# Order of the first loads, float32 ones-matmuls for three norms, and one early table load in a hybrid decoder layer

### What does this kernel compute?

```python
h = rmsnorm(x, g_mix_pre)
a_val, a_gate, q, k, v, f_logit = split(h @ w_in)          # 1024 -> 2568 columns
conv_out = silu(layernorm(causal_depthwise_conv(a_val * sigmoid(a_gate))))
attn = forgetting_attention(q, k, v, log_sigmoid(f_logit + b))   # 8 heads of 64, causal
mix = concat([conv_out, attn]) @ w_out
x = x + rmsnorm(mix, g_mix_post)                           # sums "m"
h = rmsnorm(x, g_ffn_pre)                                  # sums "x"
y = (silu(h @ w_gate) * (h @ w_up)) @ w_down               # w: 1024 x 2816 x 1024
x = x + rmsnorm(y, g_ffn_post)                             # sums "y"
```

### What was edited?

Five edits. (1) wk is issued once the first half of x0 has landed, and chunk 1 waits for wk, chunk 2 for chunk 1. (2) wv is loaded in two halves, each waited for separately. (3) wq is issued after the fourth scaling of chunk 1 instead of after chunk 0's last, and wg after the last V tile of chunk 1 has been drained instead of after the last scaling of chunk 1. (4) For three norms (m and x of the first own chunk, y of the last one) the last addition and the split are dropped: one float32 ones-matmul takes the partial sum of seven squares, a second one the eighth square. (5) A tiny logarithm on ScalarE after the last tanh.

```diff
 x_piece: dependencies of the load of x(i, g)
+        ([("wk",)] if i == 1 else [("x", 1, 3)] if i == 2 else []) + [("hs", b, 2 * g), ("hs", b, 2 * g + 1)]
 p_stream:
         P.dma("pool", ("wf",), "wf", 32768)
-        P.dma("pool", ("wk",), "wk", 1048576)
         for g in range(8):
             P.dma("sp", ("x0", g), ("xs0", g // 2), 131072, batch=2)
+        P.dma("pool", ("wk",), "wk", 1048576, [("x0", 3)])
-        P.dma("pool", ("wv",), "wv", 1048576, [("x0", 3)])
+        for g in range(2):
+            P.dma("pool", ("wv", g), ("wv", g), 524288, [("x0", 3)], half=True)
 p_kv:
-        if i == 0:
-            P.dma("pool", ("wq",), "wq", 1048576, [("hs", 0, 7)])
         if i == 1:
-            P.dma("pool", ("wg",), "wg", 2097152, [("hs", 1, 7)])
+            P.dma("pool", ("wq",), "wq", 1048576, [("hs", 1, 3)])
+            (behind the third K tile of chunk 2:)
+            if hp == 2 and i == 2:
+                P.dma("pool", ("wg",), "wg", 2097152, [("vev", 1, 3)])
+    short = lambda nm, j: j == (NOWN - 1 if nm == "y" else 0)
+    def sum_mm(nm, j, ss):
+        if not short(nm, j):
+            return group((nm + "st", j), 2, lambda ks: [(nm + "s", j)], stream="n", slot=None)
+        ...
+        return group((nm + "st", j), 2, lambda ks: [(nm + "a", j, 6) if ks[0] == 0 else (nm + "q", j, 7)], cost=1.0, step=1, stream="n", slot=last_sq[nm])
 A2, A3, N2:
-        b = yield from group(("mst", j), 2, lambda ks: [("ms", j)], stream="n")
+        b = yield from sum_mm("m", j, ss_)
 tensor engine:
+                elif u.k0 == 0:
+                    e.wait_ge(*on(kind[0] + "a", j, 6))
+                    mm(u, False, fb(u.group)[:], ones_f[:], (ssV if kind == "yst" else ssA)[:], True, False)
+                else:
+                    e.wait_ge(*on(kind[0] + "q", j, 7))
+                    mm(u, True, fb(u.group)[:], ones_f[:], sqr[u.slot][:], False, True)
 f_stream, before the last chunk's down projection:
+            if not nxt:
+                P.add("act", ("warm",), 0.2, [("ut", j, NFB - 1)], func="L")
 scalar engine:
+            elif kind == "warm":
+                act(u, et[:, 0, 0:1], epsb[:, 0:1], AF.Ln)
```

More of the change, by code:

```diff
@@ L67 @@
            "sums": "nst hst mst xst yst cvs1 cvs2 cum ctr"},
-    "act": {"exp": "ea eb", "squares": "sqx hsq cvsq mq xq yq", "tanh": "ht tg ut cvt", "norm": "nln nex mln mex xln xex yln yex hln hex cmean cvln cvex lgex lgln wex fac"},
+    "act": {"exp": "ea eb", "squares": "sqx hsq cvsq mq xq yq", "tanh": "ht tg ut cvt", "norm": "nln nex mln mex xln xex yln yex hln hex cmean cvln cvex lgex lgln wex fac warm"},
     "dve": {"begun": "init vhg", "normed": "hs hh h2", "drained": "kev vev vdv v65 qev lg lsa lsb lsc ek al bias cstv mev yev aT", "gated": "ug hu ff1 ff2", "conv": "cacc cm2a cm2b cv1 cv2 cv3 cv4",
@@ L278, in group @@
             P.add("pe", id if last else id + ("from", s), n * cost, list(after(range(s, s + n))) + (list(first_after) if s == 0 else []),
-                  stream=stream, sig=last, k0=s, k1=s + n, bank=b, opens=s == 0, key=id[1:])
+                  stream=stream, sig=last, k0=s, k1=s + n, bank=b, opens=s == 0, key=id[1:], **a)
             yield n * cost
@@ L302, in x_piece @@
         b = x_before(i)
-        P.dma(q, ("x", i, g), (q + ("_xsb" if i in X_OTHER else "_xs"), g), 262144, [("hs", b, 2 * g), ("hs", b, 2 * g + 1)])
+        P.dma(q, ("x", i, g), (q + ("_xsb" if i in X_OTHER else "_xs"), g), 262144, ([("wk",)] if i == 1 else [("x", 1, 3)] if i == 2 else []) + [("hs", b, 2 * g), ("hs", b, 2 * g + 1)])
     def load_x(i):
@@ L533, in p_kv @@
         for tb in range(4):
-            b = yield from group(("vp", i, tb), 8, lambda ks: [("wv",)], first_after=[("cum", i)])
+            b = yield from group(("vp", i, tb), 8, lambda ks: [("wv", ks[0] // 4)], first_after=[("cum", i)])
             P.add("dve", ("vev", i, tb), 0.78, [("vp", i, tb), ("wex", i), ("stv", j - 1, 1)], bank=b)
@@ L636, in f_loadx @@
             bulk.append(("x1", lambda g=g, old=old: P.dma("pool", ("x1", j, g), ("x1", j % 2), 262144, old, batch=4)))
+    short = lambda nm, j: j == (NOWN - 1 if nm == "y" else 0)
+    last_sq = {}
+    def sum_mm(nm, j, ss):
+        if not short(nm, j):
+            return group((nm + "st", j), 2, lambda ks: [(nm + "s", j)], stream="n", slot=None)
+        sqr_.give(last_sq[nm], (nm + "st", j))
+        ss.give(0, (nm + "st", j))
+        return group((nm + "st", j), 2, lambda ks: [(nm + "a", j, 6) if ks[0] == 0 else (nm + "q", j, 7)], cost=1.0, step=1, stream="n", slot=last_sq[nm])
     def sq_chain(nm, j, ob, src, ss, in_psum=None, eng="pool"):
@@ L652, in two @@
         def two():
-            if not first:
+            if ob == 7 and short(nm, j):
+                last_sq[nm] = hold["s"]
+            elif not first:
                 P.add(eng, (nm + "a", j, ob), 1.35 if eng == "pool" else 0.7, [(nm + "q", j, ob), (nm + "q", j, 0), (nm + "a", j, ob - 1)], slot=hold["s"])
@@ L659, in f @@
         def f():
+            if short(nm, j):
+                return
             _, fr = hl_.take()
@@ L710, in A3 @@
         flush("x1")
-        b = yield from group(("xst", j), 2, lambda ks: [("xs", j)], stream="n")
+        b = yield from sum_mm("x", j, ss_)
         norm_tail("x", j, b, ("xst", j))
@@ L763, in N2 @@
         flush("sqy")
-        b = yield from group(("yst", j), 2, lambda ks: [("ys", j)], stream="n")
+        b = yield from sum_mm("y", j, ssv_)
         norm_tail("y", j, b, ("yst", j))
@@ L772, in N2 @@
                     continue
-                P.add(eng, ("pfin1", j, ob), 1.7, [("yex", j), ("ya", j, 7)], slot=n // 4)
+                P.add(eng, ("pfin1", j, ob), 1.7, [("yex", j)], slot=n // 4)
                 P.add(eng, ("pfin2", j, ob), 1.7, [("pfin1", j, ob)], slot=n // 4)
@@ L1280, in tensor @@
                 begin(u)
-                e.wait_ge(*on("wv"))
                 for k in range(u.k0, u.k1):
+                    e.wait_ge(*on("wv", k // 4))
                     mm(u, k == 7, fb(u.group)[:], hT[i % 3][:, k, tb * 128:(tb + 1) * 128], winKV[:, k, 512:1024], k == 0, k == 7)
@@ L1355, in tensor @@
             elif kind in ("mst", "xst", "yst"):
+                j, = u.key
                 begin(u)
-                e.wait_ge(*on(kind[0] + "s", u.key[0]))
-                for k in range(2):
-                    mm(u, k == 1, fb(u.group)[:], ones_bf[:], hlA[:, k, :], k == 0, k == 1)
+                if u.slot is None:
+                    e.wait_ge(*on(kind[0] + "s", j))
+                    for k in range(2):
+                        mm(u, k == 1, fb(u.group)[:], ones_bf[:], hlA[:, k, :], k == 0, k == 1)
+                elif u.k0 == 0:
[4 more added lines that the diff above has]
+                    mm(u, True, fb(u.group)[:], ones_f[:], sqr[u.slot][:], False, True)
             elif kind in ("ugm", "uu"):
@@ L1507, in vector @@
         e = Lane(eng)
-        hi_done = nc.alloc_semaphore(name="f_hi_done")
         for u in todo["dve"]:
@@ L1762, in vector @@
                 TT(eng, ssV[:], ssV[:], sqr[u.slot][:], ALU.add).then_inc(s, 1)
[L1763 to L1770, removed]
             else:
@@ L1850, in gpsimd @@
                 e.wait_ge(*on("yex", j))
-                e.wait_ge(*on("ya", j, 7))
                 TT(eng, sqr[u.slot][:], mix[:, ob, :], rstd[:], ALU.mult).then_inc(s, 1)
@@ L1860, in gpsimd @@
             elif kind == "wk":
+                e.wait_ge(*on("x0", 3))
                 eng.dma_start(out=winKV[:, :, 0:512], in_=win_d[:, :, C_K:C_V]).then_inc(s, 16)
             elif kind == "wv":
+                g, = idx
                 e.wait_ge(*on("x0", 3))
-                eng.dma_start(out=winKV[:, :, 512:1024], in_=win_d[:, :, C_V:C_F]).then_inc(s, 16)
+                eng.dma_start(out=winKV[:, 4 * g:4 * g + 4, 512:1024], in_=win_d[:, 4 * g:4 * g + 4, C_V:C_F]).then_inc(s, 16)
             elif kind == "wq":
-                e.wait_ge(*on("hs", 0, 7))
+                e.wait_ge(*on("hs", 1, 3))
                 eng.dma_start(out=winQ[:], in_=win_d[:, :, C_Q:C_K]).then_inc(s, 16)
             elif kind == "wg":
-                e.wait_ge(*on("hs", 1, 7))
+                e.wait_ge(*on("vev", 1, 3))
                 eng.dma_start(out=winG[:], in_=win_d[:, :, 0:C_Q]).then_inc(s, 16)
@@ L1980, in sync @@
                     e.wait_ge(*on("hs", x_before(i), k))
+                if i == 1:
+                    e.wait_ge(*on("wk"))
                 move(u, XS(i)[:, 2 * g:2 * g + 2, :], xT_d[i, :, 2 * g:2 * g + 2, :])
```

### Where does the old version spend its time?

How to read it: one execution, slowest core, us unless ns; L and a number is a source line. 1 busy time by engine, 2 the same in 40 slices (tenths; PEclk the granted TensorE clock), 3 DMA queues, 4 the chain that set the end, 5 groups by cost and what they waited for, 6 DMA issues and landing times.

```text
span 2372.9 us, 55271 instructions; the slowest of 8 cores (2355.7 to 2372.9 us)
## 1 busy us (share of the span) xinstructions
PE 2242.3 (94%) x19712; PEld 1060.8 (45%) x19712; DVE 1027.3 (43%) x1715; ACT 1658.9 (70%) x1987; POOL 576.2 (24%) x741
## 2 busy tenths in 40 slices
PE   5998999999999989999999999999999999999996
PEld 2453444444444434444444444444444444434342
DVE  3645454555535354234233423423342442554633
ACT  3267787888877778788788878878877888322311
POOL 1432323323233331141014013101301310321301
PEclk9999999999999989999999999999999999999998
DMA  9776758578577866766635644564555455363543
GB/s 224 206 162 163 219 146 228 137 196 219 138 196 193 199 144 161 200 153 207 194 117 170 198 150 137 176 198 124 150 182 166 134 175 176 114 215 125 170 143 105
DMA packets 174023, 403.95 MB, mean 170 GB/s; under 512 B 19936, under 2 KB 52192, under 8 KB 173632
## 3 DMA queue, kind: packets, MB, share of 16 engines
q1 hardware_dynamic: 127008, 274.64, 38.8%
q0 software_dynamic: 46752, 125.78, 22.1%
HBM read 364.47 MB, written 77.86 MB: 186 GB/s over the span
## 4 chain that ended last, share of the span: by engine, by line
PE 81%; DMA 6%; issue 5%; ACT 3%; DVE 3%; POOL 1%; SPq 0%; DVEq 0%; ACTq 0%; POOLq 0%
PE pbig L1211 81%; DMA s_xs<-xT 2%; ACT s_pt L1383 2%; DMA s_wout<-w_out 1%; DMA s_kq<-kq_s 1%; DVE s_hT L1189 1%; DVE s_x L1189 1%; DVE s_tmp L1188 0%; DMA s_wr<-wd_b 0%; SPq L1970 0%; ACT L1383 0%; ACT s_sq L1383 0%; ACT s_rstd L1383 0%; DMA s_xh<-xh 0%; DMA wd_b<-w_down 0%
## 5 line engine op out<-in xcount | busy, mean ns | idle before, releaser
L1383 ACT ACTIVATE s_pt<-pbig,s_tb 128x1024 bf16<-128x1024 f32 x1024 | 1084.8, 1110 | 219.7 <-PE pbig L1211 217.8
L1211 PE MATMUL pbig<-s_h,s_wr 128*128 128x512 bf16 x2816 | 671.9, 380 | 12.9 <-DVE s_sa L1189 7.6
L1211 PEld LDWEIGHTS pbig<-s_h,s_wr 128*128 128x128 bf16 x2816 | 251.2, 98 | 314.9 <-issue 66.6
L1211 PEld LDWEIGHTS pbig<-s_kv,s_pt 128*128 128x128 bf16 x8192 | 294.5, 98 | 141.3 <-issue 103.0
L1211 PE MATMUL pbig<-s_qr,s_kv 64*128 64x512 bf16 x2048 | 320.5, 384 | 32.4 <-ACT s_pt L1383 31.0
L1211 PE MATMUL pbig<-s_kv,s_pt 128*128 128x65 bf16 x8192 | 335.3, 195 | 3.3 <-DVE s_atok L1188 1.9
L1189 DVE SCALAR_TENSOR_TENSOR s_sa<-s_th,pbig 128x512 f32<-128x512 f32 x176 | 120.7, 686 | 375.3 <-ACT s_th L1383 375.2
L1188 POOL TENSOR_TENSOR s_ssA<-s_ssA,s_sqr 128x512 f32<-128x512 f32 x112 | 150.3, 1342 | 481.8 <-ACT s_sqr L1383 473.1
L1211 PE MATMUL pbig<-s_actA,s_wr 128*128 128x512 bf16 x1024 | 244.5, 380 | 2.5 <-DMA s_wr<-wd_b 2.5
L1383 ACT ACTIVATE s_th<-pbig 128x512 f32<-128x512 f32 (+1 forms) x212 | 125.9, 594 | 163.9 <-PE pbig L1211 162.5
L1211 PEld LDWEIGHTS pbig<-s_qr,s_kv 64*128 64x128 bf16 x2048 | 73.5, 94 | 256.6 <-issue 253.2
(11 more groups left out here) (146 smaller groups left out, 2291.5 us busy)
## 6 DMA issues: line engine op xcount, KB each, us to landing
s_kv<-kv_s SPq DMA_DIRECT2D x288, 258.0 KB, 4.0
s_wr<-wg_b SPq DMA_DIRECT2D x88, 512.0 KB, 4.4
s_wr<-wu_b SPq DMA_DIRECT2D x88, 512.0 KB, 5.4
s_wr<-wd_b SPq DMA_DIRECT2D x128, 352.0 KB, 3.3
s_xs<-xT POOLq DMA_DIRECT2D x44, 512.0 KB, 6.3
s_u<-u_s POOLq DMA_DIRECT2D x32, 540.0 KB, 12.3
s_x<-xT POOLq DMA_DIRECT2D x32, 512.0 KB, 8.4
yT<-s_x SPq DMA_DIRECT2D x28, 512.0 KB, 4.8
```

What stands on the lines that cost most here:

```text
L1211: ins = eng.matmul(out, lhsT=lhsT, rhs=rhs, start=start, stop=stop, **kw)
L1383: eng.activation(out=out, in_=in_, func=func, **kw).then_inc(sems[u.sem], 1)
```

### How long did it take before?

| | |
|---|---|
| time, median of 3 runs (lowest to highest) | 2378.34 us (2377.67 to 2378.50) |
| the profiled execution's own time | 2374.5 us |
| its span (slowest core; all cores 2355.7 to 2372.9) | 2372.9 us |
| busy: TensorE, ScalarE, VectorE, GpSimd | 94%, 70%, 43%, 24% |
| mean granted TensorE clock, slowest core | 0.983 of full |
| chain that ended last: TensorE, DMA, issue, ScalarE, VectorE | 81%, 6%, 5%, 3%, 3% |

### Faster or slower?

The kernel now needs 0.88% less time.

The changed kernel takes 2359.83 us (median of 4 runs, 2358.48 to 2362.67), the kernel before 2378.42 us beside it. The ratio is 0.9912 with a 95% interval of 0.9889 to 0.9936: 18.6 us less by the medians, where 9 were forecast. Repeated on another chip the ratio was 0.9908 (0.9893 to 0.9924). Some executions, of either kernel, run several per cent longer, with a lower granted clock on one half of the chip; the ratios leave these out.

A forecast was written before the change was run, and what follows sets the result against it. TensorE was taken to set the time nearly everywhere, so savings before its first long run pass to the end. Sum: 2378.3 - 8 (start) - 2.5 (end) + 1 (two other norms) = 2369 us, 8 in 10 between 2362 and 2377.

The forecast's parts named there:

- the float32 matmuls of the two other norms add about 1 us to a busy TensorE: Norms m and x of the first own chunk: their float32 matmuls were priced as added TensorE work, +1 us.
- The start: Before TensorE's first long run: chunk 0 loads almost alone, forget logits come 10 us before 34.09, net -8 us.
- I give back 2 us: Chunk 1, waiting for K's weights, lands at 35 to 38 us; TensorE's sums of it cost 2 us.
- loads first: At the start: chunk 0's squares end late because its loads share memory with K's and V's weights and chunk 1.
- The end: Last square to logarithm: without addition, split and table load the logarithm moves from 2356.28 to about 2353.6, -2.5 us.
- The way to no gain: Chunks 1 and 2 late, TensorE waits 12 us or more, replanned middle loses a little: 2382 us; within 0.2% 0.14.

### Why was the prediction wrong?

The direction was right and the size was not: 18.6 us came, 9 were forecast, and 2359.83 us lies below the range of 2362 to 2377.

**The step that failed: "the float32 matmuls of the two other norms add about 1 us to a busy TensorE."** The two norms in the middle of the kernel were counted as work added, +1 us. They gave 5.7 us instead, known to some 3 us: with the loads and only these two norms changed the ratio was 0.9929 (0.9915 to 0.9942), with the loads alone, on another chip, 0.9953 (0.9937 to 0.9969). A shorter path in two places made the planner put the matmuls in another order for the following thousand microseconds: 8846 of 19624 stand elsewhere. The stretch from the first own chunk's output projection to the seventh's took 1228.9 to 1231.5 us in the four profiles with the old order, and 1223.2 to 1224.8 in the five with the new order and the short sums; TensorE idled 28.1 to 29.8 us there in the old order and 21.0 to 21.8 in the new. It takes both, order and short sums: the new order with the old, longer sums executed took 1231.4 us for the stretch, as TensorE then waited 5.2 us for the split sums (core 3). Short sums in the old order were not run; TensorE waited for the split only 1.1 to 1.7 us there. The prediction named a replanned middle only as a way to lose, although the planner's own span, with the two norms added to the loads, fell by 5.8 us (2326.5 to 2320.7).

**The start: "-8 us".** The mechanism held. Chunk 0 arrives nearly alone, squares end at 13.7 us (15 were forecast), scalings at 21.6 (22.5 to 24), logits at 22.5 on the slowest core: 11.4 us earlier where 10 were forecast, by the mean of six cores. "I give back 2 us" as chunk 1 comes late was nearly right as a wait: TensorE idled 2.8 us between the logits of chunk 0 and V of chunk 1, where it had not idled before. What the sum left out is behind it: in chunks 2 and 3 TensorE idled 1.0 us instead of 5.1. (V of chunk 1 ends only 2.4 us earlier than before, but the stretch up to it has also got the sums of chunk 1 and 5.7 us at half the clock.) What was left at chunk 3 is 9.4 us. The loads alone were timed 11.2 us faster (interval 7 to 15). The reason given, loads first, was half of it: with the new waits in the old order the kernel is 4.5 us slower (1.0019), because a square of chunk 1 stands in front of chunk 0's exponential; with the new order and the old, parallel loads 2.4 us are left at chunk 3. It takes both.

**The end: "-2.5 us".** The mechanism, no addition, split and table load behind the last square, held; the forecast's own times, 2356.28 and 2353.6, make 2.7 us, and the size was 3.2 us: from the last square to the logarithm 2.07 us after, 5.23 before. The table load took 1.28 us, right in front of the logarithm, and is gone from there. It now stands at 2297.26 us, 39 us ahead of the end of the last down projection. The Trainium skill, "ScalarE: Activation LUTs", section "What ACT_TABLE_LOAD costs", gives about 1283 ns for the load and 1380 ns for a drain; an estimate from it is that 2.66 us would be saved by the table alone. The trace agrees on the load. For the drain it leaves no room, and the measurement decides: the logarithm began 0.02 us behind the load, and the load 0.5 us behind the matmul.

**The way to no gain**, chunks 1 and 2 arriving so late that TensorE waits 12 us or more: it waited 2.8 us in chunk 1, as it had K and V of chunk 0 to work on until 41 us, and less than before in chunks 2 and 3.

The main cause of the outcome, stated outright: the loads with the order that belongs to them give 11.2 us (0.9953), the three norms and the early table 7.8 us (0.9967 alone), 3.2 us of these at the end and the rest through a better order of the middle, which the prediction counted as a loss of 1. By the product of the two ratios that is 0.9920, where 0.9912 was measured for the change.

### What carries over to other kernels?

Where a planner fixes the order of instructions, a change of a dependency or of an assumed duration is also a change of everything behind it: compare the orders of both programs and the spans that the planner computes for them before pricing the middle, and time the part that "only adds work" by itself. A load that is sped up helps only if no instruction that waits for a slower load stands ahead of its users on any in-order engine; look for the engine where the two chains meet (here ScalarE, a square in front of an exponential). A gain at the start should be followed through the next stages by the engine's idle time and not only by when a stage ends, as a changed order also moves work from one stage to another.

### What was not expected of the hardware?

A float32 ones-matmul of 128x512 shows as two records, 1.02 us together behind running work, where a bf16 matmul of the same size took 0.24 us there (six in 1.46 us). The Trainium skill, "FP8 and Floating Point Precision", section "TensorE Precision Notes", says that true float32 takes four passes; the trace agrees, at 4.2 times.

The granted clock is part of the comparison. In the last stretch, behind the last down projection, TensorE mostly idles (on core 1 it is busy 1.0 of 23.5 us before and 1.9 of 20.3 after), and it is granted 1.2 of 2.4 GHz: on the mean of cores 1, 3, 5 and 7 for 20.2 of 23.4 us before and 14.6 of 20.3 us after. The mean clock of a core therefore rises a little although no work ran faster, and reading it as a speedup would count the same 3 us twice. Over the whole span but this last episode the cores had about 54.5 us at half clock on the mean, before and after.
